# The gate of the experts' output: loaded and summed in the last expert instead of in the first block

## The chip, the core and the metric

The kernel runs on one core of a Trainium2 chip, in float32. The time is the device's, in microseconds, for the whole computation: two transformer blocks on 256 tokens of width 1024. TensorE multiplies matrices, VectorE, ScalarE and GpSimd work on tiles in on-chip memory (SBUF, 128 partitions) and read TensorE's results in PSUM banks, and SyncE (SP) issues the weight loads, which 16 DMA engines carry out. The engines run their own instruction streams and meet by semaphores.

## The reference, cut to what matters

```python
def adaln(cvec, w_mod, b_mod):
    m = jax.nn.silu(cvec) @ w_mod + b_mod          # w_mod: 1024 x 6144
    return jnp.split(m, 6, axis=-1)

sh1, sc1, gt1, sh2, sc2, gt2 = adaln(c, w_mod, b_mod)
...
xl_new = xl + gt1 * (mix_l @ w_out)
xl_new = xl_new + gt2 * expert_choice_ffn(modulate(xl_new, g_ffn, sh2, sc2), w_router, w1, w3, w2)
```

The sixth part, gt2, is a vector of 1024 numbers that scales what the sixteen experts give. Its weights are the last 1024 columns of w_mod, 4 MB. Each expert has w1 and w3 (1024 x 2048) and w2 (2048 x 1024), 24 MB, and works on the 32 tokens that it chose. A second part of the program, two layers of another kind, follows the first block and is not touched.

## The kernel before, in words

Weights stream through a ring of 12 slots of 1 MB (128 x 2048 floats), called units and numbered through the whole program: 8 units of w_mod for the first four chunks of 512 columns, 7 of w_in (U_WIN), 16 of w_mod for chunks 4 to 11 (U_MODB), 4 of w_out, 1 of the router, then 24 for each expert (U_EXPERT, 36), then the layers. SP issues the loads in program order. A load waits until the unit that had its slot is done: TensorE raises unit_done with the last matmul that reads a unit. The helper load (L716) takes one unit, load_pair (L724) two of an expert.

For the first two experts there is an order written out by hand. The first six ring units of expert 0 go into ring slots as before, and six more units into buffers that are idle at that time: `kept` (parts of QT and PB) and `aside` (YF, QT, PB, ZT, ZP). Their loads (load_early L823 and L825, load_aside L835, load_kept L830) wait for points of the first block by name. Four units of expert 1 go into aside[0] to aside[3] (L865). After the last of these, a loop over experts 2 to 15 issues twelve pairs each. An expert runs on TensorE as parts(0) and parts(1) (L1341, eight units each, the sums over w1 and w3), sums (L1350), turn_hidden (L1357), and eight calls of down (L1368, w2), between which the next expert's tokens are gathered; then the scatter (L1396) adds the expert's output to banks 0 to 3. VectorE and ScalarE copy the parts out of PSUM in between (L2739, L2197). After the last expert VectorE multiplies by gt2 and adds to the residual (L2962).

In the first block gt2 is made like the other chunks. modL holds silu(c) and silu(c_ctx) as 32 columns for every k, and mod_half(p, half) (L1003) multiplies 4 units for two chunks at a time, 16 matmuls a half; ScalarE copies the result to SBUF (pair_copy L2052), pair_sum(p) (L1012) sums four strips, and VectorE's mod_columns(p) (L2598) adds b_mod. These stand in the loop over the eight attention units of the block: unit i makes its scores (L1134), VectorE finds the maximum (L2609, L2611), ScalarE the exponentials (L2134), VectorE normalises (L2617, L2620), TensorE turns the result (L1155), ScalarE and VectorE copy it (L2143, L2627), and every second unit weighs the values (L1169). mod_half(i // 2, i % 2) follows the turn of unit i, so p = 3, which is gt2, lies in units 6 and 7. turn_spatial (L1182) lies ahead of the turn of unit 7. Behind the loop come the projection by w_out (`projected`, L1217: 32 matmuls, then pair_sum(3), the router's bias matmuls L1233, then 96 more), the router (L1264) and the choice of tokens.

w_s, the weights of the spatial gate (8 x 128 x 128), is loaded by ScalarE's queue into a part of QT and turned by TensorE (L1108) before column_tile(6).

Of the kernel before, what the change touches and what calls it, by code (L numbers as in the profile page):

```python
# [6 lines left out]
ALU = mybir.AluOpType  # L7
# [5 lines left out]
P = 128  # L13
D = 1024
# [11 lines left out]
NE = 16  # L26
# [13 lines left out]
U_WIN = 8  # L40
U_MODB = 15
U_WOUT = 31
U_ROUTER = 35
U_EXPERT = 36
EXPERT_UNITS = 24
U_LAYER = U_EXPERT + NE * EXPERT_UNITS
L_FFN1 = 0
L_TOK = 33
L_FEAT = L_TOK + 12
# [5 lines left out]
L_FFN2 = L_OUT + 4  # L55
LAYER_UNITS = L_FFN2 + 33
LAYER_TURNS = LAYER_UNITS // RING
assert LAYER_UNITS % RING == 0 and U_EXPERT % RING == 0 and U_LAYER % RING == 0

# [107 lines left out]
WIN_ORDER = (0, 1, 2, 5, 6, 3, 4)  # L167
WIN_UNIT = (0, 1, 2, 2, 3, 4, 5, 6)
B1_BLOCK = (0, 1, 2, 3, 6, 7, 4, 5)
# [77 lines left out]
def build(nc, a, out, const, const_at):  # L247
    with ExitStack() as ctx:
# [3 lines left out]
        def sem(name):  # L252
            return ctx.enter_context(nc.semaphore(name))
# [80 lines left out]
        const_in = sem("constants_and_paired_rows_in")  # L334
        x_in = sem("x_in")
        ctx_in = sem("ctx_in")
# [9 lines left out]
        c_silu = sem("c_silu")  # L346
        mod_lhs = sem("mod_lhs")
        part_copied = sem("part_copied")
# [154 lines left out]
        wsT = QT[:, 2048:3072].rearrange("p (g i) -> p g i", g=8)  # L503
        wsR = QT[:, 3072:4096].rearrange("p (g i) -> p g i", g=8)
        YF = YT[:].rearrange("p b c t -> p (b c t)")
# [95 lines left out]
        S_SLOTS = [BK[:, 0:512], BK[:, 512:1024], KCVf, GBf, ZP[:, 1024:1536]]  # L601


        def pair_sums(j):
# [106 lines left out]
        def _(sp):  # L711
# [6 lines left out]
            def pair(n):  # L718
                return ring[:, n % RING:n % RING + 2, :]
# [56 lines left out]
            w_in = a["w_in"][0]  # L776
            for u in range(7):
                cols256(U_WIN + u, w_in, 256 * WIN_ORDER[u])
            for ch in range(4, 12, 2):
                for half in range(2):  # L780
                    for w in range(2):
                        mod(ch + w, half)
# [29 lines left out]
            def load_in(u, e):  # L812
                load_pair(U_EXPERT + u, pair(u), rows_in(u, e), e * 2)

            def load_down(u, e):
                load_pair(U_EXPERT + 16 + u, pair(16 + u).rearrange("p i (j n) -> p (i j) n", j=2), rows_down(u, e), e * 2)

# [48 lines left out]
            for u, used in zip(range(CARRIED[1], 24, 2), (2, 4, 6, 8)):  # L866
                load_early(1, u, 24 + used)
            with sp.Fori(2, NE) as e:
                for u in range(0, 16, 2):
                    load_in(u, e)  # L870
                for u in range(0, 8, 2):
                    load_down(u, e)
# [87 lines left out]
        def _(pe):  # L960
# [122 lines left out]

            def column_tile(m):

                if m >= 4:
                    wait_tile(pe, m - 4, B1_TILE_BY, 0, 0)
                u = U_WIN + WIN_UNIT[m]
                wait_unit(pe, u)
                src = CT if m == 3 else ZT  # L1090
                for t in range(TT):
                    for k in range(KC):
                        if m == 3 and t == 0:
                            pe.wait_ge((lhs_a, lhs_v)[k % 2], 4 + k // 2 + 1)
                        last = mm(ps[:, 4 + m % 4, 256 * t:256 * t + 256], src[:, k, P * t:P * t + P],  # L1095
                                  slot(u)[:, 256 * k:256 * k + 256], start=(k == 0), stop=(k == KC - 1))
                last.then_inc(kv_full if m == 2 else unit_done, 1)

# [4 lines left out]
            for m in range(2, 6):  # L1103
                column_tile(m)
            pe.wait_ge(kept_in, 16)
            for n in range(2):
                for g in range(4):
                    last = tr(ps[:, n, P * g:P * g + P], wsR[:, 4 * n + g, :], ident)  # L1108
                last.then_inc(turn_full, 1)
            column_tile(6)  # L1110
            pe.wait_ge(heads_ready, 1)
# [80 lines left out]
            for i in range(8):  # L1192
                if 0 < i < 7:
                    first_scores(i + 1)
                if i and i % 2 == 0:
                    pair_sum(i // 2 - 1)
                if i == 7:
                    turn_spatial()
                first_turn(i)
                mod_half(i // 2, i % 2)  # L1200
                if i % 2:
                    first_weigh(i // 2)
# [22 lines left out]
            for c in (2, 3, 0, 1):  # L1225
                for k in range(4, KC):
                    projected(c, k)
            pair_sum(3)
            pe.wait_ge(bias_cols, 1)
            wait_unit(pe, U_ROUTER)  # L1230
            pe.wait_ge(modcols_out, 6)
            for k in range(KC):
# [83 lines left out]
            def expert(e, first=False, last_one=False, second=False):  # L1316

                def unit(u):

                    at_aside = first and (u in KEPT or u >= ASIDE) or second and CARRIED[0] <= u < CARRIED[1]  # L1320
                    if first and u in KEPT:
                        pe.wait_ge(kept_in, 16 + 16 * len(KEPT))
# [10 lines left out]
                    return slot(u)  # L1333

# [44 lines left out]
                for u in range(4):  # L1379
                    down(u)  # L1380
                if not last_one:
                    gather_turn(e + 2)
# [635 lines left out]
        def _(act):  # L2018
# [62 lines left out]
            act.dma_start(kgain, a["k_gain"][0].partition_broadcast(P)).then_inc(rows_in, 16)  # L2081
            act.dma_start(wsR, a["w_s"][0].rearrange("g i j -> i g j")).then_inc(kept_in, 16)
            act.wait_ge(affine_set, 6)
# [70 lines left out]
            for i in range(8):  # L2154
                if 0 < i < 7:
                    first_exp(i + 1)
                if i and i % 2 == 0:
                    first_out(i // 2 - 1)
                if i == 7:
                    for n in range(2):  # L2160
                        act.wait_ge(y_full, n + 1)
                        fn(ZT[:, 4 + 2 * n:6 + 2 * n, :], ps[:, n, :].rearrange("p (c t) -> p c t", c=2), ACT.Copy
                           ).then_inc(gm_turned, 1)
                first_turned(i)
                if i % 2:
                    pair_copy(i // 2)
# [283 lines left out]
        def _(dve):  # L2450
# [185 lines left out]
            for i in range(8):  # L2636
# [12 lines left out]
                if i == 6:  # L2649
# [5 lines left out]
                    copy(BB, over(scaleB[:, 2, :], P)).then_inc(bias_cols, 1)  # L2655
            mod_columns(3)

# [97 lines left out]
            for l in range(NL):  # L2755
# [88 lines left out]
                def combine(nth, s, w_nth, part, w=256, sums=(E0, E1, E2, E3, E4)):  # L2844

                    E0, E1, E2, E3, E4 = sums
                    if part == 0:
                        dve.wait_ge(part_copied, 8 + nth + 1)
                        dve.wait_ge(ffn_full, 3 * nth + 2)
# [672 lines left out]
```

## Time and profile before

| | |
|---|---|
| time, median of 3 runs | 2657.33 us (2656.33 to 2657.84) |
| the profiled execution | 2658.49 us, span 2656.7 us |
| mean granted TensorE clock | 0.942 |
| TensorE busy | 2305.0 us, 87% of the span |
| VectorE, ScalarE, GpSimd busy | 1268.1, 461.3, 54.5 us |
| DMA | 694.61 MB, mean 261 GB/s |
| chain that ended last | TensorE 67%, DMA 30%, VectorE 2% |

The busy shares are means over stages of a different kind. The first block takes about 200 us, the sixteen experts about 900 us, and the layers the rest. What a change in one stage is worth has to be read in that stage: in the chain of work that ended last, cut by time, and in the tables that give each engine's busy time, the clock and the DMA engines' rate for a stretch.

### The profile page before, as it was taken

What the parts mean: (1) busy time and instruction counts of PE and PEld (TensorE: products, weight loads), DVE (VectorE), ACT (ScalarE), POOL (GpSimd) and SP (SyncE); (2) the same over time, 40 slices, a digit from 0 to 9 for tenths busy, and PEclk for the clock granted to TensorE, in tenths of its full rate; (3) what the DMA queues carried; (4) which work ended last, traced back from release to release, by engine and by line L of the source; (5) the groups of instructions that cost most, each with busy time, mean ns of one, the idle gap of its engine ahead of it and who ended that gap; (6) DMA issues with size and microseconds to landing.
All of it is one profiled execution on the core that took longest, in us unless ns stands there. A gap on an engine that the chain in (4) does not pass through costs nothing.

```text
span 2656.7 us, 34326 instructions
## 1 busy us (share of the span) xinstructions
PE 2305.0 (87%) x14079; PEld 1677.0 (63%) x14079; DVE 1268.1 (48%) x2375; ACT 461.3 (17%) x1071; POOL 54.5 (2%) x63
## 2 busy tenths in 40 slices
PE   8987666566666666799999999999999999999999
PEld 5662112111111221488898799888888897799888
DVE  1531111010111110466777678767657676688665
ACT  2321010010110100111023421210110124411110
POOL 0000000000000000100010000000000010000000
PEclk8988888877888887899999999999999999999999
DMA  9789999999999999964576254554545565355540
GB/s 360 232 323 414 428 427 429 428 429 429 428 428 429 429 428 429 388 210 161 158 190 195 88 149 160 162 182 162 175 159 170 152 174 175 93 176 160 168 165 16
DMA packets 251212, 694.61 MB, mean 261 GB/s; under 512 B 11104, under 2 KB 193744, under 8 KB 225616
## 3 DMA queue, kind: packets, MB, share of 16 engines
q1 hardware_dynamic: 248624, 688.54, 69.6%
q10 hardware_dynamic: 2464, 4.33, 0.5%
q8 instruction: 88, 1.44, 0.2%
q14 instruction: 36, 0.29, 0.0%
HBM read 691.79 MB, written 1.05 MB: 261 GB/s over the span
## 4 chain that ended last, share of the span: by engine, by line
PE 67%; DMA 30%; DVE 2%; ACT 1%; SPq 1%; issue 0%; POOL 0%; DVEq 0%
DMA ring<-in_w 29%; PE banks L1459 12%; PE banks L1664 10%; PE banks L1496 4%; PE banks L1494 4%; PE banks L1497 4%; PE banks L1492 4%; PE banks L1490 4%; PE banks L1486 4%; PE banks L1488 4%; PE banks L1882 3%; PE banks L1341 2%; PE banks L1095 2%; PE banks L1368 2%; PE banks L1217 1%; PE banks L1990 1%
## 5 line engine op out<-in xcount | busy, mean ns | idle before, releaser
L1341 PE MATMUL banks<-ring,BK 128*32 128x512 f32 x2000 | 304.4, 743 | 199.9 <-DMA ring<-in_w 190.5
L1341 PEld LDWEIGHTS banks<-ring,BK 128*32 128x32 f32 x2000 | 62.7, 123 | 425.1 <-DMA ring<-in_w 257.6
L1368 PE MATMUL banks<-ring,GB 128*32 128x512 f32 x976 | 129.3, 648 | 58.5 <-DMA ring<-in_w 45.9
L2739 DVE COPY QT<-banks 128x512 f32<-128x512 f32 x32 | 20.6, 686 | 282.8 <-PE banks L1341 282.8
L2854 DVE TENSOR_TENSOR ZP<-ZP,banks 128x512 f32<-128x512 f32 (+2 forms) x90 | 61.5, 683 | 150.0 <-PE banks L1494 128.2
L2770 DVE TENSOR_TENSOR ring<-ring 128x256 f32<-128x256 f32 (+2 forms) x169 | 121.8, 721 | 0.0
L2739 DVE COPY PB<-banks 128x512 f32<-128x512 f32 x32 | 20.6, 686 | 206.6 <-PE banks L1341 206.6
L2769 DVE TENSOR_TENSOR QT<-ring 128x256 f32<-128x256 f32 (+2 forms) x130 | 75.0, 577 | 63.6 <-PE banks L1459 63.5
L1368 PEld LDWEIGHTS banks<-ring,GB 128*32 128x32 f32 x976 | 25.7, 111 | 117.2 <-DMA ring<-in_w 61.8
L2218 ACT ACTIVATE ZP<-banks 128x256 f32<-128x256 f32 x90 | 34.0, 377 | 334.6 <-PE banks L1459 231.4
L1459 PE MATMUL banks<-ring,PB 128*128 128x256 f32 x352 | 90.3, 379 | 0.0
L2859 DVE TENSOR_TENSOR ZP<-ZP,banks 128x512 f32<-128x512 f32 (+2 forms) x90 | 61.4, 682 | 57.4 <-PE banks L1492 45.9
L1882 PE MATMUL banks<-ZT,ring 128*128 128x256 f32 x384 | 87.6, 381 | 0.1
L1486 PE MATMUL banks<-ring,ZT 128*128 128x256 f32 x352 | 84.7, 379 | 0.0
L1488 PE MATMUL banks<-ring,ZT 128*128 128x256 f32 x352 | 84.6, 379 | 0.0
L1396 PE MATMUL banks<-BK,PB 128*128 128x256 f32 x256 | 68.2, 426 | 13.8 <-ACT PB L2201 13.8
L1396 PEld LDWEIGHTS banks<-BK,PB 128*128 128x128 f32 x256 | 54.0, 216 | 41.3 <-ACT PB L2201 33.0
L1882 PEld LDWEIGHTS banks<-ZT,ring 128*128 128x128 f32 x384 | 71.1, 190 | 12.3 <-issue 3.6
L2775 DVE TENSOR_TENSOR QT<-ring,QT 128x256 f32<-128x256 f32 (+2 forms) x130 | 75.4, 580 | 4.4
L2850 DVE TENSOR_TENSOR ZP<-ZP,banks 128x512 f32<-128x512 f32 (+2 forms) x90 | 61.1, 679 | 30.9 <-PE banks L1496 22.2
L2773 DVE TENSOR_TENSOR QT<-ring,QT 128x256 f32<-128x256 f32 (+2 forms) x130 | 74.7, 574 | 0.0
L1486 PEld LDWEIGHTS banks<-ring,ZT 128*128 128x128 f32 x352 | 66.8, 190 | 9.2 <-ACT ZT L2270 0.2
(567 smaller groups left out, 4480.3 us busy)
## 6 DMA issues: line engine op xcount, KB each, us to landing
ring<-in_w SPq DMA_DIRECT2D x186, 2048.0 KB, 26.0
ring<-in_w_in SPq DMA_DIRECT2D x69, 1024.0 KB, 5.4
ring<-in_ffn_w_gate SPq DMA_DIRECT2D x44, 1024.0 KB, 5.4
ring<-in_ffn_w_up SPq DMA_DIRECT2D x44, 1024.0 KB, 8.0
ring<-in_ffn_w_down SPq DMA_DIRECT2D x44, 1024.0 KB, 5.1
ring<-in_w_mod SPq DMA_DIRECT2D x24, 1024.0 KB, 12.4
ring<-in_w_out SPq DMA_DIRECT2D x10, 1024.0 KB, 7.0
ring<-in_w_branch SPq DMA_DIRECT2D x8, 1024.0 KB, 6.6
```

The costliest lines, as they stand in the source:

```text
L1341: last = mm(ps[32 * j:32 * j + 32, 4 + b, :], XE[:, k, :], weights_in[:, 512 * b:512 * b + 512], start=(k < 4), stop=(k >= 4))
L1368: last = mm(ps[32 * j:32 * j + 32, 6 + half, :], HT[:, 2 * u + i, :], w[:, D * i + 512 * half:D * i + 512 * half + 512], start=(u < 2), st ...
L1396: last = mm(ps[:, c // 2, 256 * (c % 2):256 * (c % 2) + 256], YE[:, P * c:P * c + P], SELG, start=(first and c % 2 == 0), stop=last_one, s ...
L1459: return mm(product_out(at, j), lhs, rhs, start=(k == 0 and opens), stop=end, skip_group_check=True)
L1486: return mm(at, z[:, 2 * k, 0:P], one[:, even], **kw)
L1488: return mm(at, z[:, 2 * k + 1, 0:P], one[:, odd], **kw)
L1490: return mm(at, sums[:, 3], two[:, odd], **kw)
L1492: return mm(at, z[:, 2 * k + 1, P:T], wsum[:, 2, k, 0:w], **kw)
L1494: return mm(at, sums[:, 0], wsum[:, 0, k, 0:w], **kw)
L1664: last = mm(product_out(s, i)[:, P * c:P * c + P], w[:, P * c:P * c + P], z, start=(k == 0 and c == 0), stop=(k == chunks - 1), skip_group ...
L1882: last = mm(out, slot(n)[:, 256 * k + P * (c % 2):256 * k + P * (c % 2) + P], ZT[:, k, :], start=(k == 0), stop=(k == KC - 1))
L2770: tt(b12, b22, b12, ALU.subtract).then_inc(weights_summed, 1)
```

## The change

The 16 units of w_mod become 12 (chunks 4 to 9), and w_s becomes two units of the ring between the fifth and the sixth of w_in, so U_EXPERT goes from 36 to 34. mod_half is called for i below 6 only. The last four 256-row pieces of w_mod's gate columns, 1 MB each, are loaded by SP between expert 1's last pair and the loop over the experts, into aside[4], aside[5], aside[0] and aside[1]; in the last expert VectorE multiplies the eight 128 x 1024 pieces by silu(c), a number per partition, and adds them up in GSUM (QT), and TensorE sums GSUM over the partitions with eight matmuls by a column of ones. gt2 begins as b_mod's part and VectorE adds these sums.

```diff
-U_MODB = 15
-U_WOUT = 31
-U_ROUTER = 35
-U_EXPERT = 36
+U_SPATIAL = 13
+U_MODB = 17
+U_WOUT = 29
+U_ROUTER = 33
+U_EXPERT = 34
...
+        gate_rows = [aside[4], aside[5], aside[0], aside[1]]
+        GSUM = QT[:, UNIT:UNIT + D]
...
-            for u in range(7):
+            for u in range(5):
                 cols256(U_WIN + u, w_in, 256 * WIN_ORDER[u])
-            for ch in range(4, 12, 2):
+            for half in range(2):
+                n = U_SPATIAL + half
+                load(n, slot(n)[:, 0:512].rearrange("p (g i) -> p g i", g=4),
+                     a["w_s"][0][4 * half:4 * half + 4].rearrange("g i j -> i g j"))
+            for u in range(5, 7):
+                cols256(U_SPATIAL + u - 3, w_in, 256 * WIN_ORDER[u])
+            for ch in range(4, 10, 2):
...
             for u, used in zip(range(CARRIED[1], 24, 2), (2, 4, 6, 8)):
                 load_early(1, u, 24 + used)
+            for i, (buffer, last_use) in enumerate(zip(gate_rows, (ASIDE + 5, ASIDE + 6, 24 + CARRIED[0] + 1, 24 + CARRIED[0] + 2))):
+                sp.wait_ge(unit_done, U_EXPERT + last_use)
+                sp.dma_start(buffer.rearrange("p (k n) -> p k n", k=2),
+                             w_mod[256 * i:256 * i + 256, 5 * D:6 * D].rearrange("(k p) n -> p k n", p=P)).then_inc(x_in, 16)
             with sp.Fori(2, NE) as e:
...
                 first_turn(i)
-                mod_half(i // 2, i % 2)
+                if i < 6:
+                    mod_half(i // 2, i % 2)
...
-            pair_sum(3)
             pe.wait_ge(bias_cols, 1)
             wait_unit(pe, U_ROUTER)
-            pe.wait_ge(modcols_out, 6)
+            pe.wait_ge(modcols_out, 5)
...
                 for u in range(4):
                     down(u)
+                if last_one:
+                    pe.wait_ge(mod_lhs, 3)
+                    for c in range(KC):
+                        last = mm(ps[:, 5, c:c + 1], GSUM[:, P * c:P * c + P], ones[:, 0:1], start=True, stop=True)
+                    last.then_inc(modcols_full, 1)
...
-            act.dma_start(wsR, a["w_s"][0].rearrange("g i j -> i g j")).then_inc(kept_in, 16)
...
-                if i % 2:
+                if i % 2 and i < 6:
                     pair_copy(i // 2)
...
-            mod_columns(3)
+            own(copy(gt2, vcol[:, V1["b_mod"] + 40:V1["b_mod"] + 48]))
...
+                if last_one:
+                    dve.wait_ge(x_in, 16 * (1 + len(gate_rows)))
+                    for k in range(KC):
+                        rows = gate_rows[k // 2][:, D * (k % 2):D * (k % 2) + D]
+                        if k == 0:
+                            last = ts(GSUM, rows, cs[:, 0:1], None, ALU.mult)
+                        else:
+                            last = stt(out=GSUM, in0=rows, scalar=cs[:, k:k + 1], in1=GSUM, op0=ALU.mult, op1=ALU.add)
+                        if k < KC - 1:
+                            own(last)
+                            own.settle()
+                    last.then_inc(mod_lhs, 1)
...
+                else:
+                    dve.wait_ge(modcols_full, 8)
+                    tt(gt2, gt2, ps[:, 5, 0:KC], ALU.add).then_inc(modcols_out, 1)
...
                 if l == 0:
                     dve.wait_ge(fin_cols, 1)
+                    dve.wait_ge(modcols_out, 6)
```

## Rows read from the trace of the kernel before

**Rows 1.** The page's second part: GB/s moved in 40 equal slices of the span.

```profile
GB/s 360 232 323 414 428 427 429 428 429 429 428 428 429 429 428 429 388 210 161 158 190 195 88 149 160 162 182 162 175 159 170 152 174 175 93 176 160 168 165 16
```

**Rows 2.** Stretches: us, busy us (x count) by engine, PEclk, DMA share, GB/s.

```profile
203.00:206.00 3.00, 3.00 (x32) 0.84 (x28) 0.00 (x0) 0.00 (x0) 0.00 (x0) 0.99 0.62 172
...
206.00:1099.00 893.00, 577.33 (x3877) 171.55 (x3869) 99.79 (x185) 93.01 (x126) 0.00 (x0) 0.85 1.01 428
...
1224.00:1228.00 4.00, 4.00 (x20) 3.54 (x19) 4.00 (x6) 0.68 (x2) 0.00 (x0) 1.00 1.03 423
```

**Rows 3.** The chain that ended last, in order of time: start us, us, what.

```profile
13.40 15.74 DMA ring<-in_w_mod
...
243.22 32.42 DMA ring<-in_w
```

**Rows 4.** The chain, first block up to expert 0: start us, us, what.

```profile
43.52 6.91 PE banks L1095 x32
...
144.86 1.85 PE banks L1003 x16
...
146.71 1.88 PE banks L1169 x16
...
155.69 0.80 PE banks L1012 x8
...
156.84 1.93 PE banks L1233 x16
...
159.30 22.30 PE banks L1217 x96
...
199.69 8.77 PE banks L1341 x63
```

**Rows 5.** Timeline of PE, then of DVE, at the block's last attention units.

```profile
140.70 1.92 PE L1003 MATMUL banks<-ring,BK 128*32 128x512 f32 x16
...
142.55 1.09 PE L1182 MATMUL banks<-cst,PB 128*128 128x128 f32 x8
...
142.49 1.23 DVE L2620 TENSOR_TENSOR ZP<-ZP,small 128x1024 f32<-128x1024 f32 x1
...
144.90 0.69 DVE L2627 COPY ZP<-banks 128x512 f32<-128x512 f32 x1 [1.19 <-PE banks L1155]
```

**Rows 6.** Stretches of the first block, for the granted clock (the number after POOL's).

```profile
102.00:104.00 2.00, 0.00 (x0) 0.00 (x0) 1.97 (x4) 0.00 (x0) 0.00 (x0) 1.00 0.00 0
...
104.00:105.00 1.00, 0.86 (x4) 0.89 (x5) 1.00 (x2) 0.00 (x0) 0.00 (x0) 0.52 0.00 0
...
161.00:162.00 1.00, 1.00 (x4) 0.73 (x4) 0.00 (x0) 0.00 (x0) 0.00 (x0) 0.50 1.09 451
```

**Rows 7.** Timeline of SP's queue: issues of loads, merged by line.

```profile
179.04 2.05 SPq L823 DMA_DIRECT2D ring<-in_w  x2
...
238.06 5.49 SPq L825 DMA_DIRECT2D ring<-in_w  x4
...
259.97 83.68 SPq L724 DMA_DIRECT2D ring<-in_w  x19
```

**Rows 8.** DMA issues: line, engine, count, KB each, median us to landing.

```profile
ring<-in_w SPq DMA_DIRECT2D x186, 2048.0 KB, 26.0
...
out<-ZP SPq DMA_DIRECT2D x4, 256.0 KB, 2.1
```

**Rows 9.** Timeline of the last expert, and two prices from the first block.

```profile
42.75 1.42 DVE L2472 TENSOR_SCALAR ZP<-QT,small 128x1024 f32<-128x1024 f32 x2 [7.64 <-POOL small L3416]
...
184.03 0.58 PE L1041 MATMUL banks<-cst,PB 128*128 128x1 f32 x4
...
1046.23 0.41 DVE L2734 TENSOR_SCALAR BK<-cst,small 128x256 f32<-128x256 f32 x1 [3.83 <-PE banks L1396]
...
1062.50 1.29 DVE L2739 COPY PB<-banks 128x512 f32<-128x512 f32 x2 [15.86 <-PE banks L1341]
...
1098.99 1.92 PE L1368 MATMUL banks<-ring,GB 128*32 128x512 f32 x16 [3.21 <-DMA ring<-in_w]
```

More of the change, by code:

```diff
@@ L40 @@
 U_WIN = 8
-U_MODB = 15
-U_WOUT = 31
-U_ROUTER = 35
-U_EXPERT = 36
+U_SPATIAL = 13
[3 more added lines that the diff above has]
+U_EXPERT = 34
 EXPERT_UNITS = 24
-U_LAYER = U_EXPERT + NE * EXPERT_UNITS
-L_FFN1 = 0
-L_TOK = 33
+U_LAYER = U_EXPERT + NE * EXPERT_UNITS - U_EXPERT % RING
+L_FFN1 = U_EXPERT % RING
+L_TOK = L_FFN1 + 33
 L_FEAT = L_TOK + 12
@@ L55 @@
 L_FFN2 = L_OUT + 4
-LAYER_UNITS = L_FFN2 + 33
+LAYER_UNITS = L_FFN2 + 33 - L_FFN1
 LAYER_TURNS = LAYER_UNITS // RING
-assert LAYER_UNITS % RING == 0 and U_EXPERT % RING == 0 and U_LAYER % RING == 0
+assert LAYER_UNITS % RING == 0 and U_EXPERT % 2 == 0 and U_LAYER % RING == 0
 C_A, C_BX, C_CQ, C_KC, C_KS, C_G, C_DQ, C_DV, C_DG, C_GATES = 0, 768, 2304, 2816, 3072, 3584, 3608, 4120, 4632, 5144
@@ L167 @@
 WIN_ORDER = (0, 1, 2, 5, 6, 3, 4)
-WIN_UNIT = (0, 1, 2, 2, 3, 4, 5, 6)
+WIN_UNIT = (0, 1, 2, 2, 3, 4, 7, 8)
 B1_BLOCK = (0, 1, 2, 3, 6, 7, 4, 5)
@@ L334, in build @@
         const_in = sem("constants_and_paired_rows_in")
-        x_in = sem("x_in")
+        x_in = sem("x_and_gate_rows_in")
         ctx_in = sem("ctx_in")
@@ L346, in build @@
         c_silu = sem("c_silu")
-        mod_lhs = sem("mod_lhs")
+        mod_lhs = sem("mod_lhs_and_gate_sums")
         part_copied = sem("part_copied")
@@ L503, in build @@
         wsT = QT[:, 2048:3072].rearrange("p (g i) -> p g i", g=8)
-        wsR = QT[:, 3072:4096].rearrange("p (g i) -> p g i", g=8)
         YF = YT[:].rearrange("p b c t -> p (b c t)")
@@ L812, in load_in @@
             def load_in(u, e):
-                load_pair(U_EXPERT + u, pair(u), rows_in(u, e), e * 2)
+                load_pair(U_EXPERT + u, pair(U_EXPERT + u), rows_in(u, e), e * 2)
             def load_down(u, e):
-                load_pair(U_EXPERT + 16 + u, pair(16 + u).rearrange("p i (j n) -> p (i j) n", j=2), rows_down(u, e), e * 2)
+                load_pair(U_EXPERT + 16 + u, pair(U_EXPERT + 16 + u).rearrange("p i (j n) -> p (i j) n", j=2), rows_down(u, e), e * 2)
             def load_early(e, u, used):
@@ L1082, in first_tile, with column_tile @@
                 last.then_inc(unit_done, 1)
-            def column_tile(m):
+            def column_tile(m, past_spatial=False):
                 if m >= 4:
@@ L1096, in column_tile @@
                                   slot(u)[:, 256 * k:256 * k + 256], start=(k == 0), stop=(k == KC - 1))
+                        if past_spatial and not t and not k:
+                            last.then_inc(unit_done, 1)
                 last.then_inc(kv_full if m == 2 else unit_done, 1)
@@ L1104, in _ @@
                 column_tile(m)
-            pe.wait_ge(kept_in, 16)
             for n in range(2):
+                wait_unit(pe, U_SPATIAL + n)
                 for g in range(4):
-                    last = tr(ps[:, n, P * g:P * g + P], wsR[:, 4 * n + g, :], ident)
+                    last = tr(ps[:, n, P * g:P * g + P], slot(U_SPATIAL + n)[:, P * g:P * g + P], ident)
+                    if n and not g:
+                        last.then_inc(unit_done, 1)
                 last.then_inc(turn_full, 1)
-            column_tile(6)
+            column_tile(6, past_spatial=True)
             pe.wait_ge(heads_ready, 1)
@@ L1321, in unit @@
                     if first and u in KEPT:
-                        pe.wait_ge(kept_in, 16 + 16 * len(KEPT))
+                        pe.wait_ge(kept_in, 16 * len(KEPT))
                     elif at_aside:
@@ L1332, in unit @@
                         wait_unit(pe, U_EXPERT + u, e * 2, True)
-                    return slot(u)
+                    return slot(U_EXPERT + u)
                 def parts(w):
@@ L2847, in combine @@
                     if part == 0:
-                        dve.wait_ge(part_copied, 8 + nth + 1)
+                        dve.wait_ge(part_copied, 7 + nth + 1)
                         dve.wait_ge(ffn_full, 3 * nth + 2)
```

## The prediction

> **What bounds the kernel now.** I read the GB/s line of the page first, because the change moves 4 MB of weights and the question is whether the DMA engines have room where it puts them. From the fourth slice to the sixteenth, some 900 us, they move 414 to 429 GB/s; in the first three slices 360, 232 and 323 [rows 1]. So the first block has holes and the experts' stage seems to have none. The table of stretches makes that exact: from 206 to 1099 us the DMA share is 1.01 at 428 GB/s, and the one gap near it is the 3 us before, at 172 GB/s [rows 2]. The bytes agree: sixteen experts of 24 MB less the 20 MB that the ring, the kept and the aside buffers hold beforehand are 381.7 MB, in the 896 us from 203 to 1099 that is 426 GB/s.
>
> The chain of work that ended last then says who sets the end. Its first DMA piece ends at 29.1 us, then it is engines only until 243.22, where 32.42 us of DMA into the ring begin [rows 3], and such pieces fill it up to the last expert; the last pair of the last expert finds TensorE idle for 3.21 us waiting for DMA [rows 9]. After that the layers run on from whatever time the experts end. So there are two terms: the bytes between the last hole of the DMA and the end of the experts, at one microsecond on the clock for each on the queue, and the chain of the first block, which sets when that stream can start. The start is tied to TensorE: the pair loads of expert 0 that take the place of the w_out units wait for the end of the projection and are issued at 179.04 [rows 7].
>
> **The change part by part.**
>
> Term 1, the 4 MB in the experts' stage. Four loads of 1 MB, 4.19 MB, are issued after the four pair loads that end at about 243.5 us and before the first load of expert 2, at 259.97 [rows 7]. The last of them waits for the same count of finished units (U_EXPERT+38) as expert 2's first load, so nothing behind them on SP's queue waits longer than now for a semaphore. But the transfers lie in front of expert 2's in a queue that is already full: a 2 MB pair takes 26.0 us from issue to landing [rows 8], while 2.10 MB at 428 GB/s are 4.9 us, so about five pairs are always queued. Every later expert load comes later by the time of the four. Their rows are 4 KB long, like those of ffn_w_down, which run at 423 GB/s at a share of 1.03 where they come in a bunch [rows 2], or 411 per full share; experts' rows are 16 KB at 428. I take 415: 4.19 MB / 0.415 = 10.1 us. The bounds are 9.8 us (428) and 11.7 us (360, the first slice, with 2 KB and 1 KB rows [rows 1]). The gap at 203 to 206 lies before the rows are issued and gives nothing.
>
> The Trainium skill bears on this number (DMA: Bandwidth & Descriptors, section Bandwidth: for HBM to SBUF the HBM side, about 358 GB/s for a core, is the bound). The trace disagrees, with 428 GB/s over 893 us. By the page the term would be an estimated 11.7 us in place of 10.1.
>
> Term 2, the first block's TensorE work. Gone are, of the modulation's last pair of chunks, mod_half(3, 0) and mod_half(3, 1), 16 matmuls each, the last pair_copy on ScalarE, pair_sum(3), and mod_columns(3) on VectorE. Each has to be placed against its neighbours.
> - mod_half(3, 0), 1.92 us at 140.70. The turn of the last probabilities needs VectorE's L2620, which runs from 142.49 to 143.72 behind short operations that all stay. TensorE already waited for it: the spatial turn L1182, 142.55 plus 1.09, ends at 143.64 [rows 5]. Removing it gains 0.
> - mod_half(3, 1), 1.85 us at 144.86, is in the chain, and the weighing L1169 begins behind it at 146.71 [rows 4]. Without it, L1169 waits for VectorE's copy, 144.90 plus 0.69, so it can begin at about 145.65 [rows 5]. Gain 1.06 us.
> - pair_sum(3), 0.80 us at 155.69, and the wait for its VectorE step, until L1233 at 156.84 [rows 4]: 1.15 us, all gained, since the router's matmuls now need only results that are long there.
> Sum 2.2 us. What is late next is the same chain: the 96 projections at 159.30.
>
> The clock can take part of this or add to it. Removing filler opens a gap of about 2 us on TensorE (141.8 to 143.77) and one of 0.8. The nearest row is the stretch without a matmul from 102 to 104 us, after which the granted clock is 0.52, that is 1.2 of 2.4 GHz [rows 6]. The price of such a dip can be read where there is one now: the clock is 0.50 at 161 to 162 us [rows 6], behind the wait before L1233 and its narrow matmuls, and the 96 projections behind it take 22.30 us, while 32 matmuls of the same shape at full clock take 6.91 [rows 4], so 96 take 20.7. A dip costs 1.6 us. A new one would cost 1.6; if the present one goes with pair_sum's wait, 1.6 more is gained. Bounds of the term: 0.6 and 3.8 us; I take 2.2, which is what neither or both give.
>
> The Trainium skill (TensorE: Matmul & The Clock Gate, Part 1) says that the clock is gated by how busy the array has recently been. The trace agrees, with the 0.52 behind the gap at 102 us; it speaks against taking filler matmuls out of an attention loop, and by it alone the term would be 0.6.
>
> Term 3, w_s through the ring. Its 0.5 MB leave ScalarE's queue and come as two units between the fifth and sixth of w_in. Units before the experts fall from 36 to 34. The chain has no DMA wait from 29.1 to 243.22 us [rows 3], so these loads have cover: w_in's last two come about 1.5 us later (0.52 MB at 360 GB/s [rows 1]) and are wanted tens of microseconds after their issue. If that cover were gone it would cost those 1.5 us. Zero. The w_out, router and first expert loads are issued earlier, since four fewer units stand before them, but the buffers that hold expert data before the projection ends are the same, so the DMA only idles longer before 179 us. Zero.
>
> Term 4, the sum on VectorE in the last expert: one tensor_scalar of 128x1024, 0.71 us (half of the 1.42 for two of L2472), and seven scalar_tensor_tensor of that shape, not in the trace; nearest is the two-source L2620 of 128x1024, 1.23 us [rows 5, 9]. With 0.05 us allowed between dependent steps that is 0.71 + 7 x 1.28 = 9.7 us. It starts behind L2734 at 1046.6 and ends at about 1056.3; VectorE's next work, the copies L2739, starts at 1062.50 [rows 9]. Queued behind it are those copies, and TensorE's second half waits for them, so the cover is 6.2 us, or 2.1 us for each of the seven. Zero; and the pair sums that GpSimd later writes into YT come after TensorE has passed this point. The data has been there for some 800 us.
>
> Term 5, eight matmuls of one column behind down(3), with a wait for the sum and one small VectorE add: twice the 0.58 us of four such [rows 9], 1.2 us, while TensorE has 3.21 us of idle time before the last pair's matmuls at 1098.99 [rows 9]. Zero, and 1.2 if that idle time were gone.
>
> **Sum.** +10.1 - 2.2 = +7.9 us. The profiled execution took 2658.49 us, of which 2656.7 are the span; the median of the runs is 2657.33, 1.2 below. No term scales with that difference, so I add to the median: 2665.2 us, 0.30% slower. About 0.2%, 5.3 us, is what can be told from no change.
>
> **The rivals.**
> - A, the new loads are free. If the experts' stage were limited by how fast ring slots turn over, not by the engines, loads into other buffers would use spare bandwidth, and only -2.2 is left: 2655.1. It decides wherever the DMA share falls visibly below 1 while SP waits for a unit. For it: SP does wait for TensorE at nearly every pair. Against: 1.01 over 893 us, five pairs always queued. Chance 0.05. This is the case that is not slower; being faster by over 0.2% would need 3 us more.
> - B, the first block gives back more: both halves count whole (3.8), 1.15 for the pair sum and 1.6 for a dip that goes, 6.5 in all: +3.6, 2660.9. Against: L2620 is the releaser, not TensorE. Chance 0.08.
> - C, each load pays a fixed time of its own on the queue. The four out loads of 256 KB take 2.1 us each to land [rows 8], of which 0.6 is transfer at 428 GB/s; 1.5 x 4 is 6 more: +13.9, 2671.2. It would decide if queued loads did not overlap. Against: pairs at 4.9 us each leave no room for it. Chance 0.05. The Trainium skill (DMA: Bandwidth & Descriptors, Anatomy of one DMA) gives about 2.0 us fixed for each DMA; by it this rival would be an estimated 8 us in place of 6.
>
> **How the numbers follow.** The forecast's own case has 0.82, with +6.0 (9.8 - 3.8) to +11.1 (11.7 - 0.6), 2663.3 to 2668.4. The range reaches to B below and a little over the bound above for terms that I call zero: 2660.5 to 2670.0. Slower by over 0.2%: forecast and C, 0.87. Within 0.2%: A's most and B, 0.11. Faster: 0.02.
>
> **What would show it.** After the change the stretch from the first expert-2 load to the experts' end should keep 428 GB/s and end about 8 us later, near 1107; expert 2's first matmul should wait some 10 us longer than now; L1003 has 96 matmuls in place of 128; expert 0's first matmul comes at about 197.5 in place of 199.69 [rows 4]; VectorE's eight operations end before its copies; the layers keep their length. The prediction is wrong if the DMA rate rises in the experts' stage, or if the first block is shorter by more than 4 us.

## The result and the profile after

| | before | changed |
|---|---|---|
| time, median of 7 runs each | 2657.71 us | 2664.62 us |
| lowest and highest | 2656.27 to 2658.71 | 2664.2 to 2668.27 |
| span of the profiled execution | 2656.7 us | 2662.8 us |

The changed kernel is 6.9 us slower, a ratio of 1.003 with a 95% interval of 1.0018 to 1.0041, that is 4.8 to 10.9 us. The forecast was 2665.2 us, slower, in a range of 2660.5 to 2670.0. The interval reaches a little below the 5.3 us that the prediction set as clear of no change; the median and every one of the seven runs lie above it.

The page's GB/s line answers to [rows 1], and the stretches answer to [rows 2]:

```profile
GB/s 361 207 304 410 426 428 429 429 428 428 428 429 429 429 428 428 394 231 163 160 176 191 96 149 169 158 173 164 179 164 162 156 176 175 89 179 160 166 166 16
```

```profile
201.00:204.00 3.00, 3.00 (x28) 0.80 (x24) 0.00 (x0) 0.00 (x0) 0.00 (x0) 0.86 0.68 194
206.00:1105.60 899.60, 575.34 (x3876) 171.55 (x3868) 109.59 (x194) 93.04 (x126) 0.00 (x0) 0.86 1.01 428
```

The holes of the first block are deeper (207 and 304 GB/s in the second and third slice, where 232 and 323 stood), and the experts' stage, full before at 428 GB/s, is full at the same rate and longer: its end, forecast near 1107 us, is at 1105.6. That is where the time goes. SP's queue (answering to [rows 7]) shows the four new loads before expert 2's first:

```profile
175.88 2.05 SPq L832 DMA_DIRECT2D ring<-in_w  x2
...
201.04 0.33 SPq L832 DMA_DIRECT2D ring<-in_w  x1
...
236.28 5.49 SPq L834 DMA_DIRECT2D ring<-in_w  x4
241.82 0.43 SPq L879 DMA_DIRECT2D ZT<-in_w_mod  x1
242.29 3.48 SPq L879 DMA_DIRECT2D ZP<-in_w_mod  x1
255.82 6.52 SPq L879 DMA_DIRECT2D YT<-in_w_mod  x2
262.73 12.59 SPq L727 DMA_DIRECT2D ring<-in_w  x5
```

The chain of the changed kernel, in order of time, answers to [rows 4]:

```profile
105.45 3.57 PE banks L1016 x16
109.02 1.43 PE banks L1151 x4
...
144.51 0.67 PE banks L1172 x4
...
146.44 1.95 PE banks L1186 x16
148.38 7.11 PE banks L1235 x32
155.49 1.69 PE banks L1250 x16
157.18 0.34 PE banks L1254 x8
157.52 20.92 PE banks L1235 x96
...
197.33 9.35 PE banks L1358 x63
```

Three things are to be seen. The weighing (L1186 here) begins 1.93 us behind the start of unit 7's turn (L1172), where it was 2.94; VectorE's copy, which the prediction named as what it would wait for, ends at 146.33 us, just ahead. Unit 7's turn itself comes 4.07 us behind unit 6's in the timeline, as before (4.08): the 16 matmuls that are gone there gave nothing. The router's bias matmuls (L1250) follow the projection with no pair sum and no wait between: 1.15 us gone. And the 96 projections take 20.92 us in place of 22.30, full clock throughout.

The last expert, timelines of VectorE and TensorE, answers to [rows 9]:

```profile
1056.76 0.41 DVE L2755 TENSOR_SCALAR BK<-cst,small 128x256 f32<-128x256 f32 x1 [5.92 <-PE banks L1418]
1057.09 0.75 DVE L2762 TENSOR_SCALAR QT<-ZT,small 128x1024 f32<-128x1024 f32 x1
1057.87 1.28 DVE L2764 SCALAR_TENSOR_TENSOR QT<-ZT,small,QT 128x1024 f32<-128x1024 f32 x1
...
1061.84 5.25 DVE L2764 SCALAR_TENSOR_TENSOR QT<-YT,small,QT 128x1024 f32<-128x1024 f32 x4
1068.43 1.29 DVE L2772 COPY PB<-banks 128x512 f32<-128x512 f32 x2 [1.34 <-PE banks L1358]
```

```profile
1098.86 1.95 PE L1401 MATMUL banks<-cst,QT 128*128 128x1 f32 x16
1100.74 1.92 PE L1385 MATMUL banks<-ring,GB 128*32 128x512 f32 x16
1105.65 2.99 PE L1385 MATMUL banks<-ring,GB 128*32 128x512 f32 x16 [2.99 <-DMA ring<-in_w]
```

VectorE's sum is over before its copies are due, and the last pair of units still finds TensorE waiting for DMA, for 2.99 us where it was 3.21.

From these lines the difference of the two spans adds up: the last pair of the last expert comes at 1105.65 instead of 1098.99, 6.66 us later. Of this the start of expert 0 gives -2.36 (197.33 against 199.69), the way from there to the load at 201.04 another +0.08 (3.71 against 3.63; that load stood at 203.32 before), and the stream from that load to the last pair +8.94 (904.61 against 895.67). The layers behind it are 0.56 us shorter, which gives the 6.1 us between the spans. Expert 2's first matmuls come at 288.29 instead of 282.59, behind a wait of 7.90 us for DMA; counted from the load at 201.04, its second pair is 10.0 us later than before.

### The profile page after: what moved, and what is told of

Its sections match the earlier page's. It is cut to its first block, busy times and chain, and to the rows that moved or that the text cites. A ratio compares the mean times of both kernels' runs of the same rounds, so it can differ in the third digit from the quotient of the medians.

```text
span 2662.8 us, 34297 instructions
## 1 busy us (share of the span) xinstructions
PE 2300.4 (86%) x14055; PEld 1674.6 (63%) x14055; DVE 1275.0 (48%) x2384; ACT 461.0 (17%) x1070; POOL 54.4 (2%) x63
## 3 DMA queue, kind: packets, MB, share of 16 engines
q8 instruction: 87, 1.43, 0.2%
HBM read 691.79 MB, written 1.05 MB: 260 GB/s over the span
## 4 chain that ended last, share of the span: by engine, by line
PE 67%; DMA 30%; DVE 1%; ACT 1%; SPq 0%; issue 0%; POOL 0%; DVEq 0%
DMA ring<-in_w 29%; PE banks L1481 12%; PE banks L1686 10%; PE banks L1508 4%; PE banks L1512 4%; PE banks L1518 4%; PE banks L1516 4%; PE banks L1510 4%; PE banks L1514 4%; PE banks L1519 4%; PE banks L1904 3%; PE banks L1358 2%; PE banks L1108 2%; PE banks L1385 2%; PE banks L2012 1%; PE banks L1235 1%
## 5 line engine op out<-in xcount | busy, mean ns | idle before, releaser
L1418 PE MATMUL banks<-BK,PB 128*128 128x256 f32 x256 | 68.4, 427 | 13.7 <-ACT PB L2222 13.7
L1418 PEld LDWEIGHTS banks<-BK,PB 128*128 128x128 f32 x256 | 54.1, 217 | 41.4 <-ACT PB L2222 33.0
```

Of the source, the lines that this page charges most:

```text
L1418: last = mm(ps[:, c // 2, 256 * (c % 2):256 * (c % 2) + 256], YE[:, P * c:P * c + P], SELG, start=(first and c % 2 == 0), stop=last_one, s ...
```

## The experiments

Each was timed beside the kernel before, on the same chip; differences are between the medians given. The two kernels with less of a modulation half and experts_at_slot_0 ran only once, in their trace. The profiled executions of one kernel differ by some microseconds in the first block, for a reason shown below, so single steps are read inside a trace.

**The four loads alone.** Added to the kernel before, with only a wait for them in the last expert:

```diff
                 load_early(1, u, 24 + used)
+            gate_rows = [aside[4], aside[5], aside[0], aside[1]]
+            for i, (buffer, last_use) in enumerate(zip(gate_rows, (ASIDE + 5, ASIDE + 6, 24 + CARRIED[0] + 1, 24 + CARRIED[0] + 2))):
+                sp.wait_ge(unit_done, U_EXPERT + last_use)
+                sp.dma_start(buffer.rearrange("p (k n) -> p k n", k=2),
+                             w_mod[256 * i:256 * i + 256, 5 * D:6 * D].rearrange("(k p) n -> p k n", p=P)).then_inc(x_in, 16)
```

> The kernel before, with nothing of the change but its four loads of the gate's columns, at the same place on SP's queue and into the same buffers; VectorE only waits for them in the last expert and nobody uses them. Theory of the full queue: the time of the bytes, +10 us (4.19 MB at 415 to 428 GB/s), about 2667.5. Rival A (slots turn over too slowly, the DMA engines have room): 0. Rival that the change's other parts in the last expert cost something too: this kernel then shows less than the 10.0 us by which expert 2's second pair of units came later in the changed kernel, counted from the restart of the loads.

2667.48 us against 2657.55, +9.9, ratio 1.0042 (1.0028 to 1.0056). The loads cost the time of their bytes: rival A, that ring slots and not the DMA engines set the pace, falls. Expert 2's second pair comes 10.0 us later from the restart of the loads, exactly as in the changed kernel, so the rest of the change costs nothing there. In the trace the stream from the load behind expert 0's first two units to the last pair runs from 203.54 to 1109.05, 905.51 us against 895.67, +9.8:

```profile
1109.05 1.92 PE L1373 MATMUL banks<-ring,GB 128*32 128x512 f32 x16 [1.68 <-DMA ring<-in_w]
```

**The same bytes in eight loads.**

```diff
-                sp.dma_start(buffer.rearrange("p (k n) -> p k n", k=2), ...)
+                for k in range(2):
+                    sp.dma_start(buffer[:, D * k:D * k + D], w_mod[256 * i + P * k:256 * i + P * k + P, 5 * D:6 * D]).then_inc(x_in, 16)
```

> As loads_only, but the same 4 MB in eight loads of 0.5 MB. Theory of the full queue: the same time as loads_only, within 1 us. Rival C (a fixed time for each load that nothing hides, 1.5 us): 4 x 1.5 = 6 us more than loads_only, about 2673.5.

2666.64 us, +9.1, ratio 1.0035 (1.0023 to 1.0048); the stream is 905.50 us (203.30 to 1108.80), the same as with four loads to 0.01 us. Rival C falls: four loads more in the full queue cost nothing, so a load has no fixed time of its own there. The 1.5 us that the output's four stores of 256 KB show beyond their bytes [rows 8] do not add up in a full queue. The Trainium skill (DMA: Bandwidth & Descriptors, Anatomy of one DMA) has about 2.0 us fixed for each DMA, in a section on DMAs that GpSimd issues. The loads here are issued by SP, and no such time shows in their full queue.

**The same bytes in rows of 1 KB.**

```diff
-                             w_mod[256 * i:256 * i + 256, 5 * D:6 * D].rearrange("(k p) n -> p k n", p=P))
+                             w_mod[:, 5 * D + 256 * i:5 * D + 256 * i + 256].rearrange("(k p) n -> p k n", p=P))
```

> As loads_only, but each of the four loads takes 1024 rows of 1 KB in place of 256 rows of 4 KB: the same bytes in four times as many pieces. If the price is set by the bytes alone, the same as loads_only. If the length of the rows matters as in the stretches where 1 KB rows moved at 348 GB/s, 4.19 MB / 0.348 = 12.0 us, 2 us more than loads_only.

2668.93 us, +11.4, ratio 1.0047 (1.0031 to 1.0064); the stream is 906.62 us (203.04 to 1109.66), 1.1 us more than with 4 KB rows. The length of the rows has a price, but half of what 348 GB/s would give. The intervals of the two kernels overlap, so the 1.1 us rests on the traces. SP's own issue of these loads took far longer, 28.61 us for the second of them where loads_only had 5.42:

```profile
243.79 28.61 SPq L871 DMA_DIRECT2D ZP<-in_w_mod  x1
```

One could suspect that the queue ran dry behind so slow an issue, and that this is the 1.1 us. It did not: from 270 to 290 us the DMA share is 1.05 at 397 GB/s, where loads_only has 1.01 at 421. The engines are busy throughout and move less.

**The first block's part alone.** The changed kernel less its loads and the wait for them:

```diff
-            for i, (buffer, last_use) in enumerate(zip(gate_rows, ...)):
-                sp.wait_ge(unit_done, U_EXPERT + last_use)
-                sp.dma_start(...)
...
-                    dve.wait_ge(x_in, 16 * (1 + len(gate_rows)))
```

> The changed kernel without its four loads and without the wait for them: the sum in the last expert runs on what lies in the buffers, so the gate is not computed. All the rest of the change stays. Theory: only the first block's gain is left, -2.2 us, bounds -0.6 to -3.8 with the clock: about 2655.5. Rival B (both modulation halves counted whole and a dip of the clock gone): -6.5, about 2651. Rival that the sum or the eight matmuls in the last expert cost time: above -0.6, up to +1.

2654.34 us against 2657.55, -3.2, ratio 0.9986 (0.9977 to 0.9996). That is inside the bounds of -0.6 to -3.8 and clear of rival B's -6.5 (the interval, -6.1 to -1.1, just leaves it out). With the loads' +9.9 it makes +6.7, where the whole change measured +6.9: the two terms carry it all. The interval holds the forecast's -2.2 as well. The trace shows how the clock shared in it, first the chain and then two stretches:

```profile
143.40 0.67 PE banks L1168 x4
...
145.32 3.25 PE banks L1182 x16
148.57 7.10 PE banks L1231 x32
155.68 1.69 PE banks L1246 x16
157.37 0.34 PE banks L1250 x8
157.71 20.92 PE banks L1231 x96
```

```profile
144.00:146.00 2.00, 1.17 (x9) 0.80 (x9) 0.77 (x2) 0.60 (x1) 0.00 (x0) 0.65 0.99 426
146.00:148.00 2.00, 2.00 (x13) 1.18 (x12) 0.00 (x0) 0.00 (x0) 0.00 (x0) 0.50 0.93 393
```

The dip that the prediction feared behind the new gap of unit 7 is there: clock 0.50, the level of 1.2 GHz, and the weighing takes 3.25 us instead of 1.88, so 1.4 us are given back. The dip behind the router's bias is gone: the 96 projections take 20.92 us instead of 22.30, so 1.4 us are won.

The first 43 us of a trace differ by up to 5.5 us with the same code (told below), so the block is best measured behind them, from the end of the first column tile (L1079) to expert 0's first matmul. That takes 156.1 to 158.8 us in the four traces with the first block of before (before and the three with loads only) and 153.8 to 155.1 in the four with the changed one (after, block_only, sum_twice, experts_at_slot_0). The means differ by 2.9 us, near the medians' 3.2.

**Half of a modulation half left out, in unit 6 and in unit 7.** In mod_half, for (3, 0) k runs over 0 and 1 only, or for (3, 1) over 2 and 3 only:

```diff
-                for k in range(4):
+                ks = (0, 1) if (p, half) == (3, 0) else (0, 1, 2, 3)
+                for k in ks:
```

> The kernel before with half of the matmuls of mod_half(3, 0) left out, so the gate is not computed whole. Theory: TensorE waits for VectorE's normalising at unit 7 anyway, so the turn of unit 7 comes no earlier against unit 6's (4.08 us apart in the trace of before), 0 us. Rival B: 0.9 us earlier.

> The kernel before with half of the matmuls of mod_half(3, 1) left out, so the gate is not computed whole. Theory: this half is in the chain until VectorE's copy ends, so the weighing L1169 comes 0.9 us earlier behind unit 7's turn (1.9 or 2.0 us behind its start instead of 2.87). Rival that ScalarE's copy or another step releases it: less than 0.5 us.

Both are read inside their traces (timeline of TensorE; first the kernel less half of unit 6's, then less half of unit 7's):

```profile
136.96 1.07 PE L1156 MATMUL banks<-cst,ZP 128*128 128x128 f32 x8
137.96 1.07 PE L1004 MATMUL banks<-ring,BK 128*32 128x512 f32 x8
138.95 1.09 PE L1183 MATMUL banks<-cst,PB 128*128 128x128 f32 x8
141.03 1.09 PE L1156 MATMUL banks<-cst,ZP 128*128 128x128 f32 x8 [0.98 <-DVE ZP L2621]
```

```profile
142.73 1.09 PE L1156 MATMUL banks<-cst,ZP 128*128 128x128 f32 x8
143.75 1.06 PE L1004 MATMUL banks<-ring,BK 128*32 128x512 f32 x8
144.75 1.51 PE L1170 MATMUL banks<-ZP,PB 128*64 128x256 f32 x12
```

In unit 6, eight matmuls fewer move the next turn by nothing: 4.07 us behind the turn before, where it was 4.08, and the time has become a wait of 0.98 us for VectorE. In unit 7 the weighing comes 2.02 us behind the turn's start instead of 2.87, 0.85 us earlier. The same eight matmuls on the same engine are worth nothing in one place and all their time in the other, as the prediction placed them. ScalarE's copy, the rival for unit 7, does not decide.

**Is the sum in the last expert covered?** In the changed kernel only 1.3 us lay between the sum and VectorE's copies. So the loop over k was run twice:

```diff
-                    for k in range(KC):
+                    for n in range(2 * KC):
+                        k = n % KC
...
-                        if k < KC - 1:
+                        if n < 2 * KC - 1:
```

> The changed kernel with VectorE's sum in the last expert made twice over, sixteen operations in place of eight, so the gate is twice as large. In the trace of the changed kernel VectorE was idle for only 1.3 us between the sum and its copies, not 6.2. Theory that the last expert waits for DMA and catches up: TensorE's second half starts about 8 us late and the last pair still finds TensorE idle: 0 us against the changed kernel. Rival that VectorE's place decides: 9.9 - 1.3, up to 8.6 us slower than the changed kernel.

2662.80 us, ratio to the kernel before 1.002 (1.001 to 1.0029): +4.7 where the changed kernel had +6.9, so it is not slower than that one, and the rival's further 8.6 us lie far outside the interval (2.7 to 7.7 us against before). TensorE (timeline) now does wait for VectorE, and has caught up before the end:

```profile
1073.61 7.92 PE L1358 MATMUL banks<-ring,BK 128*32 128x512 f32 x48 [6.06 <-DVE PB L2773]
1084.08 1.92 PE L1358 MATMUL banks<-ring,BK 128*32 128x512 f32 x16 [2.56 <-DMA ring<-in_w]
...
1103.73 1.92 PE L1385 MATMUL banks<-ring,GB 128*32 128x512 f32 x16 [1.79 <-DMA ring<-in_w]
```

**The gain without the price.** If TensorE's place in the chain is what counted, the gate can stay in the first block. In the kernel before, every half goes one unit earlier and the last pair sum moves ahead of unit 7's turn (pair_copy and mod_columns move with them):

```diff
+            mod_half(0, 0)
             for i in range(8):
...
-                if i and i % 2 == 0:
-                    pair_sum(i // 2 - 1)
+                if i % 2:
+                    pair_sum(i // 2)
...
-                mod_half(i // 2, i % 2)
+                if i < 7:
+                    mod_half((i + 1) // 2, (i + 1) % 2)
...
-            pair_sum(3)
             pe.wait_ge(bias_cols, 1)
```

> The kernel before, with the gate's weights and sums left in the first block, but every modulation half one attention unit earlier: the first one fills the gap of TensorE ahead of the first turn (102 to 104 us), unit 7 has none, and the last pair sum stands ahead of unit 7's turn instead of between the projection and the router's bias. Theory that TensorE's place in the chain is what counts and not how much work it has: the 1.06 us at unit 7 and the 1.15 us of the pair sum are gained without the 4 MB in the experts' stage, and up to 1.6 us if the filled gap keeps the clock at full speed there: -2.2 to -3.8 us, about 2654.5. Rival: the first half is now ahead of the first turn in TensorE's order and delays it, and the pair sum's wait for ScalarE's copy comes into the attention loop: 0 or up to 2 us slower.

2651.69 us against 2658.11, ratio 0.9978 (0.9969 to 0.9987): faster than both kernels, by 3.5 to 8.2 us against before. The median of -6.4 is more than the 3.8 expected. In the profiled execution 5.5 us of the lead stand already at 92.66 us, where the code is the same (the scatter told of below); from there to expert 0 it takes 99.5 us, against 101.5 before (98.16 to 199.69), so that the edit's own share in this trace is 2.0 us. That the reordering gains is shown, by the interval and by the steps; its size is not pinned down.

The gain does not lie where the expectation put it. At unit 7 the rival came true: TensorE now waits 1.38 us for ScalarE's pair copy ahead of the last pair sum, and unit 7's turn comes 6.15 us behind unit 6's, where it was 4.08. The gain stands before and behind: unit 6's turn comes 3.0 us sooner (38.54 us from the start of the 32 matmuls of L1143, against 41.53), with the first half in the gap and no dip there, and the pair sum's 1.15 us and the dip behind the router's bias are gone. The filled gap in the timeline:

```profile
96.31 1.92 PE L1003 MATMUL banks<-ring,BK 128*32 128x512 f32 x16
98.49 1.09 PE L1155 MATMUL banks<-cst,ZP 128*128 128x128 f32 x8 [0.26 <-DVE ZP L2621]
```

TensorE's wait ahead of the first turn is 0.26 us instead of 2.27, and the clock, 0.52 behind that gap in [rows 6], is 1.00 from 96 to 136 us here. A dip came at unit 7, where there is now no filler: 0.50 from 138 to 144 us.

**The columns earlier too.** VectorE's three operations for the router's columns at `i == 5` in place of `i == 6`:

> halves_earlier, and VectorE's three operations that make the router's scale and bias columns one attention unit earlier too (behind unit 5's copy instead of unit 6's), so that they no longer stand between the copy of unit 6 and the normalising of unit 7. Theory: the turn of unit 7 waits for VectorE's normalising, so it comes about 1 us earlier, unless it now waits for TensorE's spatial turn or the exponentials: 0.5 to 1 us below halves_earlier. Rival: the three operations delay unit 6 by what they free at unit 7: the same time as halves_earlier.

2651.65 us against 2656.83, ratio 0.9985 (0.9976 to 0.9994), 1.6 to 6.4 us faster than before; no different from halves_earlier as far as the intervals tell. The rival's number came, by another way than it said: in halves_earlier already unit 7's turn no longer waits for VectorE's normalising, which ends 1.7 us ahead of it, but for the pair sum and the spatial turn in TensorE's own order. So freeing VectorE moves nothing, and unit 7's turn comes 6.15 us behind unit 6's in this kernel too. The dip at unit 7 did not come in this trace (1.95 us for the weighing, 3.68 in halves_earlier).

**Where 1 us of the stream went.** Kernels whose experts begin at slot 0 of the ring took 895.33 to 895.69 us for the stream (905.5 with the loads), those with the change's numbering 894.67 (904.61 and 904.69). The traces show where it arises: not along the stream, but in one step of the last expert. Counted from the load that starts the stream, before and block_only agree within about 0.1 us up to 865.3 us; the next pair then comes 5.87 us later in the one and 4.89 in the other (timelines of TensorE, before and then block_only):

```profile
1068.57 1.92 PE L1341 MATMUL banks<-ring,BK 128*32 128x512 f32 x16 [1.44 <-DMA ring<-in_w]
1074.44 3.64 PE L1341 MATMUL banks<-ring,BK 128*32 128x512 f32 x16 [3.95 <-DMA ring<-in_w]
```

```profile
1065.31 2.83 PE L1354 MATMUL banks<-ring,BK 128*32 128x512 f32 x16 [2.88 <-DMA ring<-in_w]
1070.20 3.29 PE L1354 MATMUL banks<-ring,BK 128*32 128x512 f32 x16 [2.07 <-DMA ring<-in_w]
```

All eight traces of kernels with before's numbering have one such step of 5.4 to 5.9 us there; after and block_only have none, and in sum_twice TensorE is late there and would hide it. Two small units were put behind the router's, with the waits that count units raised to match:

```diff
-U_EXPERT = 34
+U_EXPERT = 36
...
+            for n in (U_ROUTER + 1, U_ROUTER + 2):
+                load(n, slot(n)[:, 0:NE], a["w_router"][0][0:P, :])
...
```

> The changed kernel with two units of 8 KB put between the router and the experts, so that the experts' pairs begin at slot 0 of the ring as in the kernel before, not at slot 10. It asks where about 1 us of the stream went: from the issue behind expert 0's first two units to the last pair's matmuls, kernels with the experts at slot 0 took 895.3 to 895.7 us and 905.5 with the four loads, kernels at slot 10 took 894.7 and 904.6 to 904.7. Theory that the place of the pairs in the ring makes the difference: about 905.5. Rival that something else of the changed program does: 904.6.

2679.71 us in its one run, 15 us slower than the changed kernel's median. Its total is no answer to the question, and SP's queue shows why:

```profile
129.28 46.77 SPq L834 DMA_DIRECT2D ring<-in_w  x3
176.09 0.91 SPq L846 DMA_DIRECT2D YT<-in_w  x2
...
178.47 0.45 SPq L846 DMA_DIRECT2D PB<-in_w  x1
```

With two more units in front, the third early pair of expert 0 takes two slots, one of which a w_out unit had before it, and has to wait for the projection, and the five loads of 1 MB behind it on the queue, whose buffers are free, wait with it: 7.3 MB that the changed kernel issues by 148.4 us start at 176. They cost 7.34 / 0.428 = 17 us of a stream that had a hole of some 2 us to give. A step meant to be neutral turned out as the clearest demonstration of what bounds this kernel. What its trace does say is that the long step of the last expert is not in it, though its experts begin at slot 0: where it should stand, from 871.2 to 900.6 us behind the stream's start, seven pairs come 4.75 to 5.04 us apart. That speaks against the place in the ring, in one trace; what in the rest of the change removes the step stays open.

## Why the prediction was right, and where it was off

- Term 1, the loads: right. 10.1 us forecast, 9.9 in the medians (7.4 to 14.9) and 9.8 in the stream alone. The bandwidth picture was right in each part: no room in the stage, no fixed time for a load, and 4 KB rows near the experts' rate (4.19 MB in 9.84 us are 426 GB/s; 415 was assumed).
- In the changed kernel itself the stream grew by only 8.94 us; without the loads but with the change's numbering it is 894.67 us, 1.0 below before, from the one step in the last expert. The prediction had no term for this, and the cause is open.
- Term 2, the first block: the placing was right step by step (0, 1.01 and 1.15 us measured for 0, 1.06 and 1.15). The size, 2.2, may be low: -3.2 in the medians alone, with 2.2 inside their interval, and 2.9 between the traces' means. What the steps do not explain is the clock. "Neither or both" dips was taken. The old one behind the router's bias is gone in every trace with the changed block, and was worth more on average than the one that was read: the 96 projections take 20.92 us in all six kernels that have no pair sum and wait there, and 22.26 to 23.80 in all six that have. (At full clock the prediction had them at 20.7.) The new dip at unit 7 came in three traces of four (3.25, 3.25 and 3.68 us for the weighing, and 1.95 in the changed kernel's own).
- That the changed kernel's own trace shows -2.36, so near to -2.2, is in part luck. The old dip gone and no new one make more than the steps alone; a longer dip at 104 to 109 us (3.57 and 1.43 us for the half and the scores, where 2.54 and 1.08 stood) took 1.4 us back and the small steps before expert 0 another 0.8. No edit lies there. In the medians a first block that gained 1.0 more than forecast is what sets 6.9 apart from 7.9.
- Term 3, w_s in the ring: nothing, as forecast; the chain has no DMA wait between 29 and 241 us.
- Term 4: the sum took 9.9 us for 9.7 forecast, but its cover was 1.3 us and not 6.2. The cover was read from one execution; in the changed kernel's trace the last scatter step (L1418) ended later against the pairs' arrival, while in block_only's, with the same code there, 5.55 us were left. The second sum showed that the cover did not matter, since a TensorE that is 6 us late catches up before the last pair: the conclusion held on a reason that the prediction had not given.
- Term 5: 1.95 us for 1.2 forecast, covered. The row was misread: the trace records each matmul call as two, so eight calls are x16 (as L1401 shows) and the row of four (x4) is two calls. Read so, the price is four times 0.58, 2.3 us, and still under the 3.21 us of idle time.
- Rival A and rival C were shown wrong by loads_only and loads_in_halves, B by less_half_6 and by the 4.07 us between the last two turns in the changed kernel.
- Of the signs that were named, the rate, the end of the stage, the 96 matmuls of the modulation and expert 0's start (197.33 for 197.5) came. Expert 2's first matmul was put some 10 us later; its wait is 7.90 us, and the 10.0 us show from its second pair on.

What was not in the prediction is the scatter of one execution, above all the clock between 26 and 40 us. The first column tile, the same code in all kernels, stands so in the chain, before and then in halves_earlier:

```profile
33.78 9.75 PE banks L1079 x32
```

```profile
30.85 7.17 PE banks L1079 x32
```

5.5 us of difference by the end of this step, with the granted clock at 0.50 from 26 to 38 us in the one and 1.00 throughout in the other. In the chain of before, TensorE's first matmuls wait for w_mod's loads until 29.1 us. The clock falls there in eleven traces of twelve, from some time between 25 and 31 us on, and the tile ends between 40.98 and 43.52 us; only halves_earlier has no such dip. What decides it is not shown. The layers, whose work is the same, scatter too: 1555.9 to 1559.9 us from the last expert's last pair to the end of the span. That is larger than everything that the change moves in the first block, and it is why parts of a few microseconds were measured by medians of many runs or inside a trace.

## What to carry to other kernels

Moving a transfer into idle buffers does not move it into idle time: ask where the queue that carries it has room, and here that was the first block, where it came from. What the change was worth lay in TensorE's order, not in its load; taking 16 matmuls of 1.9 us away gained nothing in one place and 1.0 us in another, depending on who releases the next step, and reordering them won 3.5 to 8.2 us with no transfer moved (1.6 to 6.4 in the second kernel that has the new order). The 2.4 us that the first block gave in the changed kernel's trace could not pay for 9.9 us of transfers. SP issues in order: one load that waits holds back every load behind it, whatever buffers are free, which cost 15 us here.

## What the runs showed of the hardware

- In a full queue, 4.19 MB cost 9.84 us as four loads and 9.83 us as eight; in rows of 1 KB they cost 10.95 us.
- In the six traces with the pair sum behind the first 32 projections and a wait of some 0.36 us behind it, the clock falls to its lower level (0.50) in or shortly behind the router's narrow matmuls; in the six traces without both, these matmuls and the 96 projections run at 1.00. Whether the wait or the pair sum matters was not separated.
- The clock's dips in a stretch of identical code differ from one execution to the next, by up to 5.5 us in this kernel's first 43 us.
- A VectorE scalar_tensor_tensor of 128x1024 in float32 takes 1.3 us each in a dependent row, and eight matmul calls of one column take 1.95 us; neither shape had a row before.
